# Scores and block mask of a head in one 128-row matmul, with keys and block-indicator rows staged side by side by DMA

## The edit

The queries are held twice, `Qa[0]` with the even heads in partitions 0 to 63 and `Qa[1]` with the odd heads in 64 to 127. In blocks with T of 2 or 3 the other half of each holds the mask rows, one set for each pair of heads, multiplied by a 0/1 column so that only the head's own eight rows (one for each key block, repeated in the staged rows) stay. The keys are copied by GpSimd's DMA queue from `Kt` into `kst`, which lies in `hT[0]`, beside 64 rows of block indicators that are loaded from DRAM (float32 to bf16) anew in each of these blocks. With that a head's scores and mask are one matmul of 128 rows. In blocks with T of 0 or 1 the other half of `Qa` is zero, and the matmul has 128 rows too. The attention steps of the masked blocks start at tick 3 rather than 0 and end at the same tick. In the linear attention the zeros move from the queries (`qBz`) to the state (`Sb`), at the same number of matmuls.

```diff
@@ -74,7 +76,10 @@
         else:
             ehot[32, uu] = -BIG
     ehot[31, :] -= 1.0
-    return {"cf": cf, "cb": cb, "ehot": ehot}
+    khot = np.zeros((64, S), np.float32)
+    for r in range(64):
+        khot[r, r % 8 * 256:(r % 8 + 1) * 256] = 1.0
+    return {"cf": cf, "cb": cb, "ehot": ehot, "khot": khot}
 
 
...
@@ -96,6 +101,11 @@
         self.turn = {"A": 0, "F": 0, "G": 0}
         self.step = 0
         self.steps_before = []
+        self.kst = {}
+        for g in range(nseq * nblk):
+            for pr in range(4 if g % nblk >= 2 else 0):
+                for c in range(g % nblk + 1):
+                    self.kst[g, pr, c] = 1 + sum(key[2] == c for key in self.kst)
         self.nfix = 0
         self.direct = {}
         self.items += [("aw", 0), ("aw", 1)]
...
@@ -316,6 +326,7 @@
         f, T = n - 1, n % self.nblk
         units = self.moba(T, n) if here else []
         nu = len(units)
+        u0 = 3 if T >= 2 else 0
         rest = []
         for t in range(64):
             if n == 0 and t < 20 and t % 4 == 2:
@@ -323,7 +334,7 @@
             if n == 0 and t < 24 and t % 4 == 0:
                 self.ada(t // 4 + 6, 5)
             for i in range(nu):
-                if i * MTICKS // nu == t:
+                if u0 + i * (MTICKS - u0) // nu == t:
                     units[i]()
             if here and t == 1:
...
@@ -488,11 +497,12 @@
     b31bc = sb("b31bc", (128, 8), F32)
     scan1 = sb("scan1", (128, 512), BF16)
     qAz = [sb("qAz%d" % i, (128, 2, TB), BF16) for i in range(2)]
-    qBz = [sb("qBz%d" % i, (128, 2, TB), BF16) for i in range(2)]
+    qB = sb("qB", (128, 2, TB), BF16)
     attT = sb("attT", (128, 4, 128), BF16)
+    mrow = attT
     on_ = sb("on", (128, 512), BF16)
     Sf = sb("Sf", (128, 2, 128), F32)
-    Sb = sb("Sb", (128, 2, 128), BF16)
+    Sb = sb("Sb", (128, 4, 128), BF16)
     dec = sb("dec", (128, 2, NT), F32)
     oms = sb("oms", (128, 4), F32)
...
@@ -528,6 +538,9 @@
     sq = Pt
     ab = arena[:].bitcast(BF16)
     uT = ab.rearrange("p (c t) -> p c t", t=TB)
+    h0 = hT[0][:].rearrange("p k t -> p (k t)")
+    kst = [h0[:, 0:S], h0[:, S:2 * S]]
+    Sbh = Sb[:].rearrange("p (b a) n -> p b a n", a=2)
     xs = [hT[1][:].rearrange("p k t -> p (k t)").rearrange("p (t d) -> p t d", d=D),
           ab[:, 0:8 * TB].rearrange("p (t d) -> p t d", d=D)]
...
@@ -678,6 +695,12 @@
 
         def relu_dve(g, fc):
             return fc % 2 == 1 and g + 1 < nb and (g + 1) % nblk == 3
+
+        def masked(g):
+            return (g // nblk) * (nblk - 2) + g % nblk - 2
+
+        def sc_done(e, g, pr, c):
+            ready(e, ("sc", plan.steps_before[g] + pr * 4 * (g % nblk + 1) + 4 * c + 3, 1))
 
         def gla_read(e, m):
...
@@ -810,6 +833,21 @@
                     ready(e, ("f1", 0, 8))
                 e.dma_start(out=wb_2.ap()[r0:r0 + 1024, c0:c0 + 512], in_=w_ff2_d.ap()[r0:r0 + 1024, c0:c0 + 512]).then_inc(cast_2[i], 16)
 
+            for g in range(nb):
+                if g % nblk < 2:
+                    continue
+                ready(e, ("qk", g, 3))
+                e.dma_start(out=kst[0][64:128, :], in_=khot_d.ap()[:, :]).then_inc(hot_in, 16)
+                e.dma_start(out=kst[1][0:64, :], in_=khot_d.ap()[:, :]).then_inc(hot_in, 16)
+                freed(e, ("K", g, 3))
+                for pr in range(4):
+                    for c in range(g % nblk + 1):
+                        if pr:
+                            sc_done(e, g, pr - 1, c)
+                        ks = slice(c * TB, (c + 1) * TB)
+                        e.dma_start(out=kst[0][0:64, ks], in_=Kt[0:64, pr, ks]).then_inc(kst_in[c], 16)
+                        e.dma_start(out=kst[1][64:128, ks], in_=Kt[64:128, pr, ks]).then_inc(kst_in[c], 16)
+
         @block.tensor
         def _(e):
...
@@ -946,7 +984,7 @@
                             e.wait_ge(seq0, 3 * (g // nblk) + 3)
                         for h in range(4):
                             e.matmul(ps[k][:, h * 128:(h + 1) * 128], lhsT=attT[:, h, :], rhs=gv[:, tt, h * 128:(h + 1) * 128], start=True, stop=False)
-                            mm = e.matmul(ps[k][:, h * 128:(h + 1) * 128], lhsT=qBz[h % 2][:, h // 2, csl], rhs=Sb[:, h // 2, :], start=False, stop=True)
+                            mm = e.matmul(ps[k][:, h * 128:(h + 1) * 128], lhsT=qB[:, h // 2, csl], rhs=Sb[:, h, :], start=False, stop=True)
                         mm.then_inc(full[k], 1)
                     elif step == 5:
...
@@ -1001,37 +1039,34 @@
                         k = begin(e, ("gt", g, tt, par))
                         r0 = 64 * par
                         for pr in range(4):
-                            mm = e.matmul(ps[k][:, pr * 8:(pr + 1) * 8], lhsT=Qt[r0:r0 + 64, pr, tt * 128:(tt + 1) * 128],
+                            mm = e.matmul(ps[k][:, pr * 8:(pr + 1) * 8], lhsT=Qa[par][r0:r0 + 64, pr, tt * 128:(tt + 1) * 128],
...
-                    e.wait_ge(gx, 12 * (n + 1))
+                    e.wait_ge(gx, 12 * (masked(g) + 1))
                     for tt in range(NT):
                         mm = e.matmul(ps[k][:, tt * 128:(tt + 1) * 128], lhsT=mrow[:, tt, :], rhs=ident_b, start=True, stop=True)
                     mm.then_inc(full[k], 1)
                 elif kind == "sc":
-                    _, g, st, pr, kt, lo, mj, fix, _n = it
+                    _, g, st, pr, kt, lo, fix, _n = it
+                    T = g % nblk
                     if pr == 0 and kt == 0:
                         freed(e, ("K", g, 3))
                         freed(e, ("Q", g, 3))
-                        if mj is not None:
+                        e.wait_ge(ones_s, 2)
+                        if T >= 2:
                             freed(e, ("mt", g))
+                            e.wait_ge(hot_in, 32 * (masked(g) + 1))
+                        elif g >= nblk:
+                            e.wait_ge(qz_s, 2 * (g // nblk))
+                    if T >= 2 and kt % 4 == 0:
+                        e.wait_ge(kst_in[kt // 4], 32 * plan.kst[g, pr, kt // 4])
                     for par in range(2):
                         k = begin(e, ("sc", st, par))
-                        r0 = 64 * par
-                        mm = e.matmul(ps[k][:, lo:TB], lhsT=Kt[r0:r0 + 64, pr, kt * 128:(kt + 1) * 128], rhs=Qt[r0:r0 + 64, pr, lo:TB],
-                                      start=True, stop=(mj is None))
-                        if mj is None:
-                            mm.then_inc(full[k], 1)
-                    if mj is not None:
-                        for par in range(2):
-                            k = at["sc", st, par][0]
-                            r0 = 64 * par
-                            hot = A(cb, r0 * 288 + r0 + (2 * pr + par) * 8 + mj, [[288, 64], [0, 128]])
-                            e.matmul(ps[k][:, lo:TB], lhsT=hot, rhs=maskT[r0:r0 + 64, lo:TB], start=False, stop=True).then_inc(full[k], 1)
+                        keys = (kst[par] if T >= 2 else Kt[:, pr, :])[:, kt * 128:(kt + 1) * 128]
+                        e.matmul(ps[k][:, lo:TB], lhsT=keys, rhs=Qa[par][:, pr, lo:TB], start=True, stop=True).then_inc(full[k], 1)
                 elif kind == "pv":
                     _, g, st, pr, kt, lo, first, last = it
...
@@ -1175,12 +1210,14 @@
                 elif kind == "Q":
                     _, g, pr, _s = it
                     k = ready(e, ("Q", g, pr))
-                    e.activation(out=Qt[:, pr, :], in_=ps[k][:, :], func=AF.Identity, scale=0.125).then_inc(free[k], 1)
+                    e.activation(out=Qa[0][0:64, pr, :], in_=ps[k][0:64, :], func=AF.Identity, scale=0.125)
+                    e.activation(out=Qa[1][64:128, pr, :], in_=ps[k][64:128, :], func=AF.Identity, scale=0.125).then_inc(free[k], 1)
                 elif kind == "sqq":
                     g = it[1]
                     ready(e, ("kn", g))
                     freed(e, ("Q", g, 3))
-                    e.activation(out=sq[:], in_=Qt[:], func=AF.Square).then_inc(qsq, 1)
+                    e.activation(out=sq[0:64, :, :], in_=Qa[0][0:64, :, :], func=AF.Square)
+                    e.activation(out=sq[64:128, :, :], in_=Qa[1][64:128, :, :], func=AF.Square).then_inc(qsq, 1)
                 elif kind == "V":
                     _, g, tt, _s = it
...
@@ -1196,7 +1233,9 @@
                 elif kind == "mt":
                     g = it[1]
                     k = ready(e, ("mt", g))
-                    e.activation(out=maskT[:], in_=ps[k][:, :], func=AF.Copy).then_inc(free[k], 1)
+                    for pr in range(4):
+                        ac = e.activation(out=Qa[0][64:128, pr, :], in_=ps[k][64:128, :], func=AF.Identity, scale=cf[64:128, 332 + 2 * pr:333 + 2 * pr])
+                    ac.then_inc(mt_s, 1)
                 elif kind == "gla":
                     _, g, step, c = it
...
@@ -1206,7 +1245,8 @@
                         ready(e, ("bo", c))
                         if tt == 0 and g % nblk == 0:
                             e.wait_ge(seq0, 3 * (g // nblk) + 3)
```

(49 more changed lines are left out.)

## The computation

```python
gate = jnp.einsum('bhqd,bhnd->bhqn', q_c, k_mean)      # k_mean: mean key of each block of 256
gate = jnp.where(blk_ids < own, gate, -jnp.inf)
gval, gidx = lax.top_k(gate, 3)
s_sel = q_c @ k_sel^T + bias[t5_bucket(rel)]           # keys of the chosen blocks
s_own = q_c @ k_own^T + bias[t5_bucket(rel)]           # own block, causal
p = softmax(concat(s_sel, s_own))
out = p_sel @ v_sel + p_own @ v_own
```

## Baseline

| | |
|---|---|
| time of 3 runs | 3954.9, 3955.67, 3973.72 us (median 3955.67) |
| profiled execution, span of the slowest core | 3951.0 us |
| TensorE, VectorE, ScalarE busy | 3622.0 (92%), 2029.2 (51%), 1908.8 us (48%) |
| mean granted TensorE clock | 0.965 of full speed on the slowest core, 0.968 median of each die |
| window 800 to 900 us: TensorE, VectorE, ScalarE busy | 91.83, 59.73, 51.98 us; granted clock 0.97, DMA share 0.36 |
| window 900 to 1000 us: the same | 96.08, 41.95, 57.68 us; granted clock 1.00, DMA share 0.33 |
| 32 projection matmuls (L892) at 800.88 us | 7.08 us, the next matmul starts 7.01 us after the first |
| MLP and other projections (L885), TensorE | 1298.7 us, 5473 matmuls; share of the chain that ended last 28% |
| score matmuls (L1025) | 245.0 us busy, 1280 matmuls; idle before them 24.2 us |
| loads of x, 512 KB each, without a cast | 8.8 us to landing, median |

### Its profile

The page is one execution under the profiler, slowest core; times in us unless marked ns, Lnnn a source line. Parts: engine busy times, 40 slices in busy tenths (PEclk is TensorE's granted clock), DMA queues, the critical chain, the costliest instruction groups (busy, mean ns, idle before and its releaser), DMA issues.

```text
span 3951.0 us, 65030 instructions; the slowest of 8 cores (3920.9 to 3951.0 us)
## 1 busy us (share of the span) xinstructions
PE 3622.0 (92%) x18893; PEld 1575.7 (40%) x19254; DVE 2029.2 (51%) x4197; ACT 1908.8 (48%) x3858; POOL 32.4 (1%) x51
## 2 busy tenths in 40 slices
PE   5848799999999999999999999999999999999988
PEld 2324344433444443343344444343344444443333
DVE  2245365464565655374465646465375646446442
ACT  2334436545453645546453545646544454645531
POOL 1000000000000000000000000000000000000000
PEclk7859899999999999999999999999999999999989
DMA  9988953443435353452445444352354545352244
GB/s 226 190 179 143 180 169 97 135 149 106 147 126 192 118 182 108 128 160 77 140 148 165 146 141 159 118 160 86 107 171 150 162 138 171 94 180 91 86 142 135
DMA packets 476271, 562.99 MB, mean 142 GB/s; under 512 B 12719, under 2 KB 445183, under 8 KB 475940
## 3 DMA queue, kind: packets, MB, share of 16 engines
q1 hardware_dynamic: 446612, 529.63, 42.6%
q0 software_dynamic: 29328, 29.18, 5.7%
HBM read 544.96 MB, written 61.87 MB: 154 GB/s over the span
## 4 chain that ended last, share of the span: by engine, by line
PE 73%; DVE 10%; DMA 6%; issue 6%; ACT 4%; DVEq 0%; ACTq 0%; SPq 0%; POOL 0%; POOLq 0%
PE ps L885 28%; PE ps L921 21%; PE ps L1046 7%; PE ps L1025 4%; PE ps L892 3%; PE ps L1034 2%; DVE s_rp L1414 2%; DMA s_wslot<-wb 2%; DMA s_x<-w_ada 2%; PE ps L911 1%; PE ps L872 1%; DVE s_x L1420 1%; DMA wb_in<-w_in 1%; ACT s_Pt L1237 1%; DVE s_t L1433 1%
## 5 line engine op out<-in xcount | busy, mean ns | idle before, releaser
L885 PE MATMUL ps<-s_hT,s_wslot 128*128 128x512 bf16 x5473 | 1298.7, 385 | 64.1 <-DMA s_wslot<-wb 32.9
L1237 ACT ACTIVATE s_Pt<-ps,s_nbias 128x512 bf16<-128x512 f32 (+3 forms) x1280 | 728.7, 621 | 652.4 <-PE ps L1034 359.7
L921 PE MATMUL ps<-s_wslot,s_arena 128*128 128x512 bf16 x4017 | 923.0, 379 | 4.2
L885 PEld LDWEIGHTS ps<-s_hT,s_wslot 128*128 128x128 bf16 x5632 | 542.1, 99 | 690.9 <-issue 109.9
L921 PEld LDWEIGHTS ps<-s_wslot,s_arena 128*128 128x128 bf16 x4096 | 397.8, 98 | 458.7 <-issue 0.2
L1531 DVE TENSOR_TENSOR s_arena<-s_arena 128x512 bf16<-128x512 bf16 x512 | 217.8, 425 | 660.1 <-ACT s_arena L1252 652.7
L1252 ACT ACTIVATE s_arena<-ps 128x512 bf16<-128x512 f32 x448 | 266.5, 595 | 423.6 <-PE ps L885 423.1
L892 PE MATMUL ps<-s_wslot,s_hT 128*128 128x512 bf16 x1507 | 342.0, 382 | 27.0 <-DMA s_wslot<-wb_in 15.2
L1046 PE MATMUL ps<-s_Pt,s_Vint 128*128 128x512 bf16 (+3 forms) x1217 | 335.8, 353 | 28.6 <-issue 10.5
L1504 DVE TENSOR_TENSOR s_Pt<-s_Pt,s_Mown 128x256 bf16<-128x256 bf16 (+1 forms) x512 | 126.8, 255 | 291.6 <-ACT s_Pt L1237 277.9
L1025 PE MATMUL ps<-s_Qt,s_Kt 64*128 64x512 bf16 (+3 forms) x1280 | 245.0, 356 | 24.2 <-ACT s_Pt L1237 20.2
(11 more groups left out here) (175 smaller groups left out, 3021.1 us busy)
## 6 DMA issues: line engine op xcount, KB each, us to landing
s_wslot<-wb SPq DMA_DIRECT2D x256, 1024.0 KB, 5.3
s_wslot<-wb_in SPq DMA_DIRECT2D x93, 1024.0 KB, 6.7
s_R<-x SPq DMA_DIRECT2D x128, 512.0 KB, 8.8
s_wslot<-wb_out SPq DMA_DIRECT2D x32, 1024.0 KB, 8.2
out<-s_x SPq DMA_DIRECT2D x60, 512.0 KB, 4.8
wb<-w_ff POOLq DMA_DIRECT2D x16, 1024.0 KB, 37.1
s_arena<-w_ada SPq DMA_DIRECT2D x4, 2048.0 KB, 24.1
s_x<-w_ada SPq DMA_DIRECT2D x8, 1024.0 KB, 17.2
```

The costliest lines, as they stand in the source:

```text
L885: mm = e.matmul(ps[k][:, :], lhsT=wv(sl)[:, kc, c0:c0 + 128], rhs=hT[w][:, kc, :], start=(kc == 0), stop=(kc == 7))
L921: mm = e.matmul(ps[k][:, :], lhsT=uT[:, fc, tt * 128:(tt + 1) * 128], rhs=wv(sl)[:, fl, :], start=(fc == 0), stop=(fc == 31), skip_group_c ...
L1237: e.activation(out=Pt[:, (2 * st + par) % NPT, lo:TB], in_=ps[k][:, lo:TB], func=AF.Exp, bias=nbias[:, h:h + 1], scale=1.0).then_inc(free[ ...
```

## Timing with the edit

About level: a run takes 0.29% less time than it did.

The changed kernel takes 3952.46 us and the kernel before 3966.11 us (medians of 20 runs each), and the ratio is 0.9971, with a 95% interval of 0.9959 to 0.9983: 0.29% faster, some 11 us. In some runs of either kernel the cores of one die (0 to 3 or 4 to 7) or of both had a lower granted clock and took longer; this ratio and all others leave those runs out. The forecast was 3930 us.

The account below looks back on a forecast made before the run. TensorE was taken to bound the kernel in the key loop. Gross gain of about 72 us less 47 (32 stall, 10 lower clock, 5 ScalarE) left 25 us faster: 3930 us, range 3880 to 3990.

Parts of the forecast that it names:

- the price of the split mask rows: ScalarE's split copies of queries and mask in the masked blocks: may add 5 us.
- What the steps gain: Key loop's attention steps: 0.17 us saved in each of 384 masked steps, 65 us; with unmasked steps about 72 us gross.
- The blocks without a mask: 256 unmasked steps: lose the pairing, 96 full-width pay about 0.05 us each, narrow ones gain in switches; some 7 us gained.
- The reading behind the forecast: Score matmuls in the key loop: two 64-row ones do not queue; the pair spans 0.39 us, the next starts after 0.22.
- What the later start costs: Masked blocks' first scores come three feed-forward groups later, about 6.5 us, counted only as time for staging to land.
- What the staging costs: Wait before a masked block's first scores: 4 us stall, eight times, 32 us, plus some 10 us of lower clock.
- The block rows: Load for each masked block, fetched once the last gated projection has read the buffer: estimated to take 10 to 12 us.
- the strongest way to the other side: Staging's casting loads take 37.1 us or so, stall some 12 us eight times, about 4000 us; slower by over 0.5%: 0.23.

## Looking back

### Why the prediction was wrong

The direction was right and the size was not: 25 us were forecast, and the kernel got about 11 us faster, ratio 0.9971. The step that failed is the price of the split mask rows: 5 us on ScalarE in the forecast, 22.6 us measured, and what shows it is TensorE waiting for VectorE. Two other steps were off as well, by about as much and in opposite directions, and cancelled.

**What the steps gain: counted too low.** The forecast took a masked step of two 64-row score matmuls and two 64-row mask matmuls at 0.61 us, one of two 128-row matmuls at 0.44, and came to 72 us over all steps. With the staging left out, the mask rows not made per pair (so no mask is applied) and the steps started at the first tick of the key loop, as in the kernel before, the gain was 2.2% of the span, some 89 us. A masked step, taken with the eight feed-forward matmuls ahead of it and the two value matmuls behind, got 0.21 us shorter, 2.80 to 2.59, where 0.17 were forecast: 81 us in 384 steps, not 65. The blocks without a mask gained some 22 us, where 7 were forecast. The linear attention's part of the change alone measured 1.0013, so nothing that can be seen comes from there.

The reading behind the forecast was right: two 64-row matmuls on different halves of the partitions run at once, so that the two pairs, 0.22 us each, cost no more than two 128-row matmuls, 0.44. Counting the 150.4 us of busy time of the mask matmuls as the gain would have given far too much. What was gained is the switch between 64-row and 128-row forms: 0.10 us ahead of the scores and 0.10 behind the mask, of the 0.21. The Trainium skill, page "TensorEngine Tiling (Array Packing)", section "Key Properties", has it that changing the tiling mode drains TensorE; the traces agree, with eight feed-forward matmuls at 1.82 us ahead of 64-row scores and 1.72 us ahead of 128-row ones.

**What the later start costs: left out of the sum.** To give the staging time, the steps of masked blocks start at tick 3. The forecast took this as making the stall shorter and put no price on it. The same kernel without staging and without mask rows per pair measured 0.9776 with the start at tick 0 and 0.9814 with the start at tick 3, both by the median span of a die's four cores at a granted clock of 0.964 or more: some 15 us. TensorE's wait for exp is 19.0 us with the first and 39.5 with the second, against 20.2 in the kernel before. It was luck that the gain counted 17 us too low and these 15 us left out nearly cancelled: net of the late start the gain measured 73.7 us, next to the 72 of the forecast.

**What the staging costs: right in size.** The forecast was a stall of 4 us in each of eight blocks, 32 us, and 10 us of lower clock. The trace has eight waits for staged keys, 37.5 us in all, and the kernel without staging took 3912.61 us, ratio 0.9871, 40 us less than the changed one. By the lengths of the blocks 32 us of it are idle time and 13 us time in which TensorE ran slower. Sixteen matmuls put into the wait to fill it left the ratio at 0.9966, but they took only some 12 us off the time at half clock, so they say little about its price. The block rows, 256 KB each, landed in 8.1 us, where 10 to 12 were estimated, but the wait ended on the copies of the keys (64 KB each, 3.3 us), which the estimate had no time for; the strongest way to the other side, casting loads as slow as the weight casts (37.1 us), did not happen.

**What the split copies cost: the step that failed.** The forecast put 5 us on ScalarE's split copies of queries and mask, and nothing on VectorE. The mask rows of the odd heads are four operations of VectorE on 64 partitions, 2.71 us together in the trace, and they stand in its list ahead of an operation on the tile `t`, which frees the banks for TensorE's transposes. There TensorE was waiting for VectorE already, 1.38 us in the block looked at, and now waits 4.02: 2.64 us more, as much as that operation starts later. Over the run this wait went from 17.3 to 38.4 us. With the mask rows of each pair left out beside the staging, it was 17.4 us, and the ratio went from 0.9871 to 0.9814: 22.6 us, where 5 were forecast. Some 13 of the 23 us were idle time; with it went time at half clock in the masked blocks (8.5 to 4.9 us and 8.0 to 3.4). ScalarE's three operations were left out together with VectorE's four, so their share of the 22.6 us is not shown.

This is the main cause of the small gain: some 89 us gained by the steps, 15 given back by their later start, 40 by the staging, which had been foreseen, and 23 by the mask rows, of which 5 had been; 11 are left.

The Trainium skill, page "VectorE: DVE Perf Modes", section "The TRN2 errata", gives 120 + FD cycles at 0.96 GHz for an operation from PSUM at the plain rate, a time that goes by the columns (FD); an estimate from it is 0.66 us for 512 columns. The trace has the four on 64 partitions 0.66 us apart from start to start, each 0.73 us long. Another operation from PSUM, of one kind on both, takes 0.69 us (median) on 64 partitions as on 128 (lines in the last part).

### What to carry to other kernels

Before a copy is split by halves of the partitions or by heads, look at which engine it lands on and what that engine's next instruction releases: an operation on 64 partitions costs as much time as one on 128, and 2.64 us put ahead of a tile that TensorE waits for came out as 2.64 us of waiting, though VectorE was busy only half of the time. Look one wait further too: the next wait for VectorE fell by 5.9 us over the run, so that 21.1 us more of the one wait were some 15 of the two. Take the price of paired 64-row matmuls from start to start, not from busy time, and count the switch to and from the 128-row form with it. A later start has a price of its own. Here three ticks cost some 15 us, and two ticks more, which hid the 37.5 us of waiting for staged keys, gave back only about 8 us by the mean span of the cores, and nothing beyond the noise in the slowest core's time.

### What the runs showed of the hardware

- A pair of 64-row matmuls on the two halves of the partitions spans 0.39 us, as one does, and its successor starts 0.22 us after it; a pair of 128-row ones spans 0.59 to 0.61 us. From one feed-forward group to the next (eight matmuls of 128 rows, a step's scores and mask, two value matmuls) it is 2.80 us with four 64-row matmuls in the step and 2.59 with two of 128 rows.
- One operation of VectorE, from PSUM with 512 columns, takes 0.69 us (median) on 64 partitions and on 128. ScalarE's copy of 512 columns of queries takes 0.59 us on 64 partitions and 0.60 on 128. VectorE's, after the change, core 0:

```profile
834.87 1.39 DVE L1514 SCALAR_TENSOR_TENSOR s_qAz<-ps,s_arena 64x512 bf16<-64x512 f32 x2 [0.86 <-PE ps L923]
836.28 0.69 DVE L1515 SCALAR_TENSOR_TENSOR s_qB<-ps,s_arena 128x512 bf16<-128x512 f32 x1
```

- The granted clock fell to half at both of the longer pauses of a masked block: from 826.5 to 833.3 us, beginning in the pause of 4.02 us that ends at 827.75, and from 850.4 to 857.3 us, just after the pause of 3.86 us that ends at 850.15. Stretches of 25 us around them, before (core 0) and after (core 0), with TensorE's, its weight loads', VectorE's, ScalarE's and GpSimd's busy times, the granted clock, the DMA share and GB/s:

```profile
845.00:870.00 25.00, 20.65 (x122) 9.26 (x125) 17.25 (x31) 11.64 (x19) 0.00 (x0) 0.93 0.35 119
870.00:895.00 25.00, 24.09 (x133) 9.06 (x134) 8.76 (x21) 15.15 (x34) 0.00 (x0) 1.00 0.27 85
```

```profile
825.00:850.00 25.00, 17.44 (x104) 9.62 (x104) 18.31 (x33) 8.07 (x13) 5.15 (x10) 0.86 0.46 124
850.00:875.00 25.00, 23.52 (x106) 10.05 (x107) 6.39 (x15) 15.61 (x34) 2.07 (x4) 0.86 0.32 95
```

  What it costs is seen best where the staging was left out: 30 us less at half clock went with 13 us less of busy time for the same matmuls.
- The unmasked blocks with T of 0 lost most of their half-clock time (6.8 us before, 1.1 after) and got 3.8 us shorter. Two blocks of the kernel before with no half-clock time are 196.2 us long, so some 2 of the 3.8 us go with the clock. Why it holds there was not looked into further.
